# The second value slab is asked for when the sixth x tile is in, not the fourth

## What was changed

GpSimd's queue waits for x tile 5 (the sixth) and not for tile 3 (the fourth) ahead of the request for the second value slab. What stands behind the request on that queue, the zeroing of three key tiles, follows it.

```diff
             tk._waits("pool", tk._deps(("g0",), ()))
             vones(1)
             kzero(0)
-            wait_x(3)
+            wait_x(5)
             issue_v(1)
             kzero(1)
             kzero(2)
```

## The program it belongs to

```python
h = rms_norm(x, norm_mix_pre)
u_pool, q, k, v, g_pool, g_attn = split(h @ w_in)      # 512 | 1536 | 1536 | 1536 | 1024 | 1024
y_pool = pool_mixer(u_pool, w_pool_grp, pool_scale) @ w_pool_br
q, k = rope(q), rope(k)                                # 24 heads of 64, three dilations (1, 4, 16)
y_attn = merge(dilated_window_attention(q, k, v)) @ w_attn_br
mix = (sigmoid(g_pool) * y_pool + sigmoid(g_attn) * y_attn) @ w_out
x = x + rms_norm(mix, norm_mix_post)
h2 = rms_norm(x, norm_ffn_pre)
x = x + rms_norm((silu(h2 @ w_gate) * (h2 @ w_up)) @ w_down, norm_ffn_post)
```

## Baseline

| | |
|---|---|
| time, median of 3 | 1138.67 us (1138.08 to 1140.77) |
| the profiled execution | 1136.9 us, span of its slowest core 1135.3 us |
| TensorE busy | 1085.4 us, 96% of the span |
| VectorE, ScalarE, GpSimd busy | 524.7, 471.5, 99.4 us |
| DMA, mean over the span | 73 GB/s |
| the chain that ended last | PE 81%, ACT 7%, DVE 5%, issue 4%, DMA 2% |

### Its profile

How to read it: one execution, slowest core, us unless ns; L and a number is a source line. 1 busy time by engine, 2 the same in 40 slices (tenths; PEclk the granted TensorE clock), 3 DMA queues, 4 the chain that set the end, 5 groups by cost and what they waited for, 6 DMA issues and landing times.

```text
span 1135.3 us, 19722 instructions; the slowest of 8 cores (1133.5 to 1135.3 us)
## 1 busy us (share of the span) xinstructions
PE 1085.4 (96%) x6896; PEld 591.1 (52%) x6896; DVE 524.7 (46%) x819; ACT 471.5 (42%) x892; POOL 99.4 (9%) x181
## 2 busy tenths in 40 slices
PE   3999999999999999999999999999999999999995
PEld 2857565557765795444444444444444444444442
DVE  4754758765477675343437776212211121222221
ACT  5544477656566567322225878211111111211111
POOL 6620000000000000002000000211111000000000
PEclk9999999999999999999999999999999999999998
DMA  9851201120133205616005641744554210333321
GB/s 236 199 90 22 44 11 20 29 38 11 20 57 43 34 3 92 114 18 94 1 1 187 205 147 57 102 75 76 78 81 73 38 20 1 112 113 110 111 94 56
DMA packets 31920, 82.67 MB, mean 73 GB/s; under 512 B 4016, under 2 KB 4272, under 8 KB 31696
## 3 DMA queue, kind: packets, MB, share of 16 engines
q0 software_dynamic: 18768, 36.31, 21.5%
q1 hardware_dynamic: 13056, 45.10, 12.3%
HBM read 100.93 MB, written 16.78 MB: 104 GB/s over the span
## 4 chain that ended last, share of the span: by engine, by line
PE 81%; ACT 7%; DVE 5%; issue 4%; DMA 2%; ACTq 0%; SPq 0%; DVEq 0%; POOL 0%; POOLq 0%
PE ps L173 67%; PE ps L170 13%; ACT arena L184 6%; DVE arena L187 2%; DMA arena<-x 2%; DVE arena L190 2%; DVE arena L201 1%; ACT arena L255 1%; PE ps L176 0%; DVE ps L187 0%; DVE arena L197 0%; ACTq L68 0%; SPq L210 0%; DVEq L68 0%; ACT L255 0%
## 5 line engine op out<-in xcount | busy, mean ns | idle before, releaser
L173 PE MATMUL ps<-arena 128*128 128x512 bf16 (+2 forms) x4304 | 926.1, 368 | 8.3 <-ACT arena L184 6.8
L173 PEld LDWEIGHTS ps<-arena 128*128 128x128 bf16 x4304 | 412.9, 98 | 471.9 <-issue 16.3
L184 ACT ACTIVATE arena<-ps 128x512 bf16<-128x512 f32 (+5 forms) x578 | 353.0, 619 | 607.4 <-PE ps L173 501.3
L187 DVE TENSOR_TENSOR arena<-ps,arena 128x512 bf16<-128x512 f32 (+3 forms) x332 | 223.8, 677 | 430.2 <-PE ps L173 326.6
L170 PE MATMUL ps<-arena 128*128 128x256 bf16 (+5 forms) x2336 | 223.3, 239 | 7.8 <-DVE arena L201 2.8
L170 PEld LDWEIGHTS ps<-arena 128*128 128x128 bf16 x2336 | 167.8, 105 | 31.3 <-issue 14.2
L187 DVE TENSOR_TENSOR arena<-arena 128x512 bf16<-128x512 bf16 (+2 forms) x208 | 108.5, 524 | 69.8 <-ACT arena L184 60.8
L184 ACT ACTIVATE arena<-arena 128x1 f32<-128x1 f32 (+4 forms) x155 | 84.8, 551 | 34.6 <-DMA arena<-x 13.6
L187 DVE TENSOR_TENSOR ps<-ps,arena 128x512 f32<-128x512 f32 x96 | 67.2, 700 | 10.3 <-DVE arena L187 0.5
L190 DVE SCALAR_TENSOR_TENSOR arena<-arena 128x1024 bf16<-128x1024 f32 (+2 forms) x49 | 63.0, 1288 | 18.3 <-ACT arena L184 14.3
L176 PE MATMUL ps<-arena 128*128 128x128 bf16 x256 | 21.7, 234 | 20.6 <-DVE arena L190 19.7
(11 more groups left out here) (26 smaller groups left out, 97.8 us busy)
## 6 DMA issues: line engine op xcount, KB each, us to landing
arena<-x SPq DMA_DIRECT2D x32, 512.0 KB, 5.5
y<-arena SPq DMA_DIRECT2D x31, 512.0 KB, 2.9
arena<-y SPq DMA_DIRECT2D x16, 512.0 KB, 4.2
arena<-w_qk POOLq DMA_DIRECT2D x24, 256.0 KB, 4.1
arena<-w_fg POOLq DMA_DIRECT2D x22, 256.0 KB, 4.4
arena<-w_fu POOLq DMA_DIRECT2D x22, 256.0 KB, 6.0
arena<-w_fd POOLq DMA_DIRECT2D x11, 512.0 KB, 8.0
arena<-w_gt POOLq DMA_DIRECT2D x16, 256.0 KB, 4.3
```

Of the source, the lines that this page charges most:

```text
L173: tk.op("pe", lambda e: e.matmul(out, lhsT=lhsT, rhs=rhs, start=start, stop=stop), reads, writes, mark)
L184: tk.op("act", lambda e: e.activation(out=out, in_=in_, func=func, **kw), reads, writes)
L187: tk.op(eng, lambda e: e.tensor_tensor(out=out, in0=in0, in1=in1, op=op), reads, writes)
```

## Timing with the edit

About level: a run takes 0.15% more time than it did.

The changed kernel takes 1140.05 us (median, 1139.36 to 1141.12) against 1138.27 us for the kernel before in the same comparison: ratio 1.0015, 95% interval 1.0008 to 1.0022. It is slower by 1.8 us, a small loss but one that its interval keeps apart from zero. The profiled execution took 1139.81 us, its slowest core's span is 1138.3 us; the profiled execution of before, 1136.9 us, was quicker than any of the timed ones of that kernel (lowest 1137.08 us), so the two spans differ by more (3.0 us) than the medians.

A forecast was written before the change was run, and what follows sets the result against it. In the first 50 us TensorE waits for data and the DMA engines set the pace. A gap end moved by -1.2 to +0.2 us, gains mostly lost later, gave -0.5 to +0.5 us: 1138.5 us, 8 in 10 within 1136.7 to 1140.6.

The forecast's parts named there:

- What holds TensorE in this stage, and that only its end counts: First 50 us: TensorE waits for data, DMA engines set the pace; only when its nearly gapless run from 30.7 us begins counts.
- The moment of the request: Second slab's request on GpSimd's queue: moves by about 3 us, to 17 to 18.5; the slab lands at 28.3 to 29.5.
- the sum: Gap end at 28.5 to 29.9 for 29.73 (-1.2 to +0.2 us), most of a gain lost later: -0.5 to +0.5 us.
- The tiles behind it: x tiles five to eight lose a rival for the DMA engines and come 1 to 1.5 us sooner.
- The free gap: TensorE's 3.12 us stop before the seventh tile's transposes at 29.73; the wait for the later slab falls in the same gap.
- the slab came just in time: Before the change, the second slab lands at 26.2, for the last two of eighteen matmuls that end at 26.61.
- The clock: TensorE at a low clock after the longer stop, as much again as 2 us of waiting; counted only if the slab is later.
- the way to the slower side: Slab lands at 31 to 32 us; 2 us waiting, as much at low clock: 1142.5 us; slower by over 0.3%: 0.06.
- The zeroing on GpSimd: Key-tile zeroing behind the request ends near 30 us, ahead of GpSimd's copies at 31.90.

## Looking back

### Why the prediction was wrong

**The main cause.** The second value slab now lands 6.5 us later (median of the cores 31.2 us, before 24.7), and TensorE, which works in order, stops for it; that made the kernel 1.8 us slower (1140.05 against 1138.27 us). The slab is asked for at 20.3 us in place of 14.4 and is some 11 us on its way in both kernels, while the matmuls ahead of its first use end between 27.8 and 29.7. Every core waits for it, 1.7 to 4.7 us, and the transposes of the seventh x tile, whose data are ready, stand behind those matmuls: they start at 31.6 in place of 29.3 us. Put back alone, with the zeroing left late, the early request brought the time to that of the kernel before (ratio 0.9999, 0.9990 to 1.0009); the late request alone, with the zeroing brought forward, kept the loss (1.0018, 1.0009 to 1.0028); a request 2.6 us later still cost 5.6 us in all (1.0045).

**What holds TensorE in this stage, and that only its end counts.** This was right. From the stage to the end of the kernel the loss is carried through: the next stage starts 3.1 us later and the slowest core's span is 3.0 us longer. The median time grew by 1.8 us only; the two profiled executions differ by more than the medians because that of before was a quick one.

**The moment of the request: the step that failed first.** The prediction let the sixth tile land at 17 to 18.5 us, because the slab would no longer share the DMA engines with it, and so moved the request by 3 us and the landing to 28.3 to 29.5. The sixth tile was no sooner in, and the request went out at 19.8 to 20.6, a shift of 5.9 us. The sixth tile landed at 19.8 us after the change (median of the cores) and at 18.9 to 19.2 in the other five kernels, in two of which the slab was asked for early and in three late. The reason shows in the queues of the kernel before, on its slowest core (queue, packets, MB, share of the 16 DMA engines; q1 carries the x tiles, q0 the slabs). From 16 to 18.6 us, that is until the sixth tile is in:

```profile
q1 hardware_dynamic: 232, 0.84, 101.5%
q0 software_dynamic: 6, 0.00, 0.1%
```

and from 19 to 23 us:

```profile
q0 software_dynamic: 99, 0.41, 65.2%
q1 hardware_dynamic: 117, 0.41, 37.1%
```

The slab, asked for at 14.83 us, did not move before the sixth tile was in, so it was no rival of that tile. On all eight cores its queue had at most 15% of the engines from 17 to 18 us, and the sixth tile landed at 18.7 to 19.7: there was little to win by holding the slab back. Had the sum been made with the times as the trace had them, 18.82 for the sixth tile and 11.4 us for the slab, the landing would have been 30.2, behind the 29.73 that the sum used as the end of the gap.

**The tiles behind it came sooner, and it was worth nothing.** By the medians the seventh tile landed 1.6 us and the eighth 2.7 us sooner; on the slowest cores the eighth tile's squares started at 23.84 us in place of 26.30. That is more than the 1 to 1.5 us forecast. The seventh tile was scaled by 27.12, and its transposes could have started at 28.98, at the end of the sixteen matmuls; they started at 31.98. A gain of one input is lost when the engine's order puts a later input ahead of it.

**The free gap was read on one core.** The sum hid the later slab in a stop of 3.12 us ahead of the seventh tile's transposes, as the slowest core of the kernel before shows it. On the other seven cores of the same run that stop is 0, 0, 0, 0, 0.33, 0.67 and 1.80 us: there was hardly a gap to hide in. On four of them the eighteen matmuls, of 3.38 to 4.05 us, stood directly ahead of those transposes. That the slab came just in time was also true of the slowest core alone: there it landed 0.5 us ahead of its first matmul, on the other seven 2.7 to 4.9 us ahead. A landing 6.5 us later used up all of that.

**The clock, a term left out of the sum.** Behind the stop the eighteen value matmuls took 2.9 to 3.8 us on seven cores, against 2.13 on the eighth, and the granted clock of 30 to 35 us was 0.66 on the slowest core, a mixture of its levels of 1.2 and 2.4 GHz. From the seventh tile's transposes to the eighth's it took 3.9 us in place of 2.4: another 1.5 us, which the prediction named only for its slower branch. On one core the clock fell across the stop: the sixteen matmuls ahead of it took 1.91 us at a granted clock of 1.00, and the mean of 30 to 35 us was 0.69. On the others those sixteen took 2.8 to 3.6 us, so the engine was slow already, and behind the stop it stayed so on all but one. In the kernel before, six cores were as slow ahead of the seventh tile's transposes (3.3 to 4.1 us for the eighteen), but with a stop of 0.67 us at most they did the next eighteen in 2.13 to 2.28 us; the slowest core alone, with its stop of 3.12 us, went from 2.13 to 3.27. That the stop is what keeps or makes the engine slow is shown by filling it: with ten matmuls whose products nobody reads ahead of the slab's first one, the transposes started nearly as late (31.3 us), the clock of that stretch was 0.99 to 1.00, the eighteen took 2.13 us on all cores, and the next stage started 1.9 us sooner, at 53.4 in place of 55.3 us. The Trainium skill, "TensorE: Matmul & The Clock Gate", under "HAM oscillation — how this bites in real kernels", says that a wait for data between bursts of matmuls lets the clock fall, so that the next burst starts slow. This trace agrees on seven cores by the durations, on six of them by the granted clock too (0.66 to 0.70). The length of the stop alone does not decide: 1.68 us, the shortest of the eight, had no slow burst behind it, but with the late slab and the zeroing brought forward a stop of 1.42 us had one of 3.24 us.

**The account.** 2.3 us for the later transposes and 1.5 us for the clock make 3.8 us; the next stage starts 3.1 us later. The rest, 0.7 us, comes back: the waits of up to 1.08 us that several cores had at the ninth and tenth tiles' transposes before are gone, covered by the delay.

**The range, and the way to the slower side.** The measured 1140.05 us lies inside the 1136.7 to 1140.6 us that the prediction gave, but by luck: its sum of -0.5 to +0.5 us let the stop for the slab vanish in a gap that most cores do not have. What came is the way that it counted as unlikely, a slab at 31 to 32 us, 2 us of waiting and as much again at a low clock. The slab and the wait are what the rows show (31.2 and 2.3 us); at 1142.5 us that way was priced too high, since the clock took 1.5 us and the waits that went away were not counted against it.

**The zeroing on GpSimd.** That it would not matter was right, though it ended at 32.46 us and not near 30, and the cosine copies then followed it at once. Both halves tried apart say so: late zeroing alone cost nothing (ratio 0.9999), and late zeroing brought forward won nothing back.

### What to carry to other kernels

A request can be moved only by the time that its transfer lands ahead of its first use: before it is moved, add its measured time on the way to the moment at which the new condition was really met, without crediting the move with gains of its own, and compare that with the first instruction that needs it, on every core and not only the one that the page shows. Here the time in hand was 0.5 us on the slowest core and 2.7 to 4.9 on the others, and the move took 6.5. Whether two transfers are rivals is read from when their packets move and not from when they were asked for. On an engine that works in order, an input that comes late also holds back work behind it that is ready. And where a stop cannot be avoided, look at the granted clock behind it: here the later transposes cost 2.3 us, and the slow matmuls after the stop 1.5 us more.

### What was not expected of the hardware

- Both slabs took 9.6 to 12.7 us from request to landing, on every core of all six kernels, wherever the second was asked for between 13.5 and 23.1 us; the DMA engines were busy throughout (share 0.95 to 1.05 from 20 to 35 us, on all cores before and after). So moving a request moved the landing by about as much.
- A slab that has been asked for does not compete at once. On the slowest core of the kernel before, it was asked for at 14.83 us, and its queue had 0.1% of the DMA engines from 16 to 18.6 us; then it had 65.2% from 19 to 23 us, beside 37.1% of the x tiles' queue. What holds it until then stays open. The Trainium skill, "DMA: Bandwidth & Descriptors", under "Queues, rings and completion order", says that an engine takes turns between the queues that have work. The shares from 19 to 23 us agree in that both queues move, but not in equal parts.
- The granted clock does not tell all: on one core of the changed kernel it is recorded as 1.00 from 20 to 40 us, while sixteen 256-column matmuls there took 3.62 us, against 1.91 us on another core at a recorded 1.00. How long equal matmuls took is the surer sign of how fast the engine ran.
- Ten matmuls for nothing, placed in a wait, went with a quicker kernel although the slab was late: 1138.20 us, against 1139.81 us of the kernel with the late slab, the zeroing brought forward and no such matmuls (ratios 1.0005 and 1.0018, whose intervals overlap slightly).
